# Difference attention with plain fp32 scores and values in place of split fp32r products

## The edit

The rotated queries and keys are summed on VectorE straight into a plain fp32 region, with no high and low part; the values are evicted once, by ScalarE, in plain fp32. The scores and the products with the values are one plain fp32 matmul each instead of three fp32r ones. The turned probabilities are copied once, by ScalarE, and the waits on the low parts become waits on that copy. Three waits on the rotation's low parts become waits on the rotated sum, and ScalarE waits for an earlier rotated sum before it writes a fifth and later tile of its ring.

```diff
-            sp.wait_ge(r_lo, 8)
+            sp.wait_ge(r_full, 8)
@@ ScalarE
-            def turned_hi(u, ready, done, out_sem):
-                h, q = divmod(u, TT)
-                act.wait_ge(ready, u + 1)
+            def d_keep_turned(w):
+
+                h, q = divmod(w, TT)
+                act.wait_ge(e_turned, w + 1)
                 if h >= 2:
-                    act.wait_ge(out_sem, h - 1)
-                act.copy(turned_unit(h, q, 0),
-                         bank[6 + u % 2][:, 0:(q + 1) * P].rearrange("p (k n) -> p k n", n=P)).then_inc(done, 1)
+                    act.wait_ge(e_out, h - 1)
+                act.copy(plain_unit(h % 2, q),
+                         bank[6 + w % 2][:, 0:(q + 1) * P].rearrange("p (k n) -> p k n", n=P)).then_inc(e_kept, 1)
...
-            def rope_hi(act, i):
-                act.wait_ge(r_full, i + 1)
-                act.copy(part[1][:, i, :], rope_c[:, i % 2, :]).then_inc(r_hi, 1)
...
             def rope_in(i):
 
                 act.wait_ge(acc_ready, RES["dqk"] + i + 1)
+                if i >= 4:
+                    act.wait_ge(r_full, i - 3)
...
             for i in range(TT):
                 act.wait_ge(acc_ready, RES["dv"] + i + 1)
-                act.activation(part[2][:, i, :], bank[(RES["dv"] + i) % BANKS][:], ACT.Identity,
-                               scale=r_col[:, TT + i:TT + i + 1]).then_inc(ev_hi, 1)
+                act.activation(over[2][:, i, :], bank[(RES["dv"] + i) % BANKS][:], ACT.Identity,
+                               scale=r_col[:, TT + i:TT + i + 1]).then_inc(acc_free, 1)
@@ VectorE
-            def values_lo(name, col, seen):
-                for i in range(TT):
-                    acc = result(RES[name] + i)
-                    dve.wait_ge(ev_hi, seen + i + 1)
-                    dve.scalar_tensor_tensor(part[2][:, 4 + i, :], acc[:], r_col[:, col + i:col + i + 1],
-                                             part[2][:, i, :].bitcast(F32), ALU.mult, ALU.subtract).then_inc(acc_free, 1)
...
-            def turned_lo(u, hi_sem, lo_sem):
-                h, q = divmod(u, TT)
-                dve.wait_ge(hi_sem, u + 1)
-                dve.tensor_tensor(turned_unit(h, q, 1),
-                                  bank[6 + u % 2][:, 0:(q + 1) * P].rearrange("p (k n) -> p k n", n=P),
-                                  turned_unit(h, q, 0).bitcast(F32), ALU.subtract).then_inc(lo_sem, 1)
...
-                dve.tensor_tensor(rope_c[:, i % 2, :], rope_c[:, i % 2, :], rope_s[:, i % 2, :], ALU.add).then_inc(r_full, 1)
-                dve.wait_ge(r_hi, i + 1)
-                dve.tensor_tensor(part[1][:, 8 + i, :], rope_c[:, i % 2, :], part[1][:, i, :].bitcast(F32), ALU.subtract).then_inc(r_lo, 1)
+                dve.tensor_tensor(over[1][:, i, :], rope_c[:, i % 2, :], rope_s[:, i % 2, :], ALU.add).then_inc(r_full, 1)
...
-            values_lo("dv", TT, 3 + 4)
@@ GpSimd
                 if i >= 2:
-                    pool.wait_ge(r_lo, i - 1)
+                    pool.wait_ge(r_full, i - 1)
@@ TensorE
-                if u >= 2:
-                    pe.wait_ge(lo_sem, u - 1)
+                if w >= 2:
+                    pe.wait_ge(e_kept, w - 1)
...
-                mm = split3(pe, bank[h % 2][:, k * P:], part[2][:, k, col:col + P], part[2][:, 4 + k, col:col + P],
-                            turned_keys(h, k, 0), turned_keys(h, k, 1), k == 0, k == TT - 1)
+                mm = pe.matmul(bank[h % 2][:, k * P:], over[2][:, k, P * h:P * (h + 1)], plain_keys(h % 2, k), start=k == 0, stop=k == TT - 1)
...
-                split3(pe, bank[4 + u % 2][:, 0:n], part[1][rows_, h, q * P:(q + 1) * P], part[1][rows_, 8 + h, q * P:(q + 1) * P],
-                       part[1][rows_, 4 + h, 0:n], part[1][rows_, 12 + h, 0:n], True, True).then_inc(e_score, 1)
+                pe.matmul(bank[4 + u % 2][:, 0:n], over[1][rows_, h, q * P:(q + 1) * P], over[1][rows_, 4 + h, 0:n],
+                          start=True, stop=True).then_inc(e_score, 1)
...
-            pe.wait_ge(r_lo, 8)
+            pe.wait_ge(r_full, 8)
```

More of the change, by code:

```diff
@@ L282, in build @@
         mv_raw = x[:, 4:8, :]
-        turned = part[2][:, 8:18, :].rearrange("p a b -> p (a b)").rearrange("p (s b n) -> p s b n", s=2, n=P)
         plain = over[2][:, 8:13, :].rearrange("p a b -> p (a b)").rearrange("p (b n) -> p b n", n=P)
@@ L298, in plain_keys @@
             return plain[:, first:first + TT - k, :].rearrange("p b n -> p (b n)")
[L300 to L308, removed]
         flat2 = part[2][:].rearrange("p a b -> p (a b)")
@@ L481, in build @@
         r_perm, r_cos = sem("rope_swapped"), sem("rope_cos_ready")
-        r_full, r_hi, r_lo = sem("rope_ready"), sem("rope_hi"), sem("rope_lo")
-        e_score, e_biased, e_exp, e_prob, e_turned, e_thi, e_tlo, e_out, e_sq, e_copied, e_stat, e_var, e_std, e_rec, e_bc, e_full, e_hi, e_lo = (
+        r_full = sem("rope_ready")
+        e_score, e_biased, e_exp, e_prob, e_turned, e_kept, e_out, e_sq, e_copied, e_stat, e_var, e_std, e_rec, e_bc, e_full, e_hi, e_lo = (
             sem("d_" + n) for n in ("scores_ready", "scores_masked", "exp_ready", "probs_ready", "probs_turned",
-                                    "turned_hi", "turned_lo", "out_ready", "sq_ready", "out_copied", "stat_added",
+                                    "turned_kept", "out_ready", "sq_ready", "out_copied", "stat_added",
                                     "variance_ready", "std_ready", "rstd_ready", "bc_ready", "normed", "normed_hi", "normed_lo"))
@@ L891, in _ @@
                     x_copy(i - 3)
-                if i >= 2:
-                    rope_hi(act, i - 2)
             for i in range(6, 8):
@@ L897, in _ @@
                     x_copy(7)
-                rope_hi(act, i)
                 split_hi(BLK["dv"] + i - 6 + AHEAD)
@@ L954, in _ @@
                 if 2 <= w < 4 * DH + 2:
-                    turned_hi(w - 2, e_turned, e_thi, e_out)
+                    d_keep_turned(w - 2)
                 if 10 <= w < 14:
@@ L1572, in _ @@
                     split_lo(BLK["mv"] + 3)
-                if 3 <= w < 4 * DH + 3:
-                    turned_lo(w - 3, e_thi, e_tlo)
                 if w >= 11 and (w - 11) % TT == 0:
@@ L2120, in a_spread_sums, with d_turn, d_weigh @@
                 mm.then_inc(a_spread, 1)
-            def turn_probs(u, probs, ready, lo_sem, done):
-                h, q = divmod(u, TT)
-                pe.wait_ge(ready, u + 1)
-                if u >= 2:
-                    pe.wait_ge(lo_sem, u - 1)
+            def d_turn(w):
+                h, q = divmod(w, TT)
+                pe.wait_ge(e_prob, w + 1)
+                if w >= 2:
+                    pe.wait_ge(e_kept, w - 1)
                 for k in range(q + 1):
                     place = k if h % 2 == 0 else q - k
-                    mm = pe.transpose(bank[6 + u % 2][:, place * P:(place + 1) * P], probs[:, k * P:(k + 1) * P], CI(C_IDENT))
-                mm.then_inc(done, 1)
-            def weigh_values(h, k, col, lo_sem, done, copied):
+                    mm = pe.transpose(bank[6 + w % 2][:, place * P:(place + 1) * P], d_p[:, 2 * w % 6, k * P:(k + 1) * P], CI(C_IDENT))
+                mm.then_inc(e_turned, 1)
+            def d_weigh(h, k):
                 if k == 0:
-                    pe.wait_ge(lo_sem, TT * (h + 1))
+                    pe.wait_ge(e_kept, TT * (h + 1))
                     if h >= 2:
-                        pe.wait_ge(copied, h - 1)
-                mm = split3(pe, bank[h % 2][:, k * P:], part[2][:, k, col:col + P], part[2][:, 4 + k, col:col + P],
-                            turned_keys(h, k, 0), turned_keys(h, k, 1), k == 0, k == TT - 1)
+                        pe.wait_ge(e_copied, h - 1)
+                mm = pe.matmul(bank[h % 2][:, k * P:], over[2][:, k, P * h:P * (h + 1)], plain_keys(h % 2, k), start=k == 0, stop=k == TT - 1)
                 if k == TT - 1:
-                    mm.then_inc(done, 1)
+                    mm.then_inc(e_out, 1)
             pe.wait_ge(h_rows_lo, 1)
@@ L2332, in _ @@
                 if 7 <= w < 4 * DH + 7:
-                    h, k = divmod(w - 7, TT)
-                    weigh_values(h, k, P * h, e_tlo, e_out, e_copied)
+                    d_weigh(*divmod(w - 7, TT))
                 if 2 <= w < 4 * DH + 2:
-                    turn_probs(w - 2, d_p[:, 2 * (w - 2) % 6, :], e_prob, e_tlo, e_turned)
+                    d_turn(w - 2)
                 if w % 2 == 0 or w >= 4 * DH:
```

## The computation

```python
dq = rope(dq.reshape(B, S, 2 * N_DIFF_HEADS, DIFF_HEAD_DIM), pos)
dk = rope(dk.reshape(B, S, 2 * N_DIFF_HEADS, DIFF_HEAD_DIM), pos)

def diff_attention(q, k, v, lam):
    S = q.shape[3]
    scale = DIFF_HEAD_DIM ** -0.5
    outs = []
    for blk in range(S // Q_BLOCK):
        lo, hi = blk * Q_BLOCK, (blk + 1) * Q_BLOCK
        qb = q[:, :, :, lo:hi]
        kb = k[:, :, :, :hi]
        s = jnp.einsum('bhcqd,bhckd->bhcqk', qb, kb).astype(jnp.float32) * scale
        mask = (lo + jnp.arange(Q_BLOCK))[:, None] >= jnp.arange(hi)[None, :]
        s = jnp.where(mask, s, -jnp.inf)
        p = jax.nn.softmax(s, axis=-1)
        p_diff = p[:, :, 0] - lam * p[:, :, 1]
        outs.append(jnp.einsum('bhqk,bhkv->bhqv', p_diff.astype(v.dtype), v[:, :, :hi]))
    return jnp.concatenate(outs, axis=2)
```

## Where the time went without the edit

| what | value |
|---|---|
| time, median of 3 runs | 1604.54 us (1604.24 to 1606.34) |
| the profiled execution | 1604.41 us, span 1602.6 us |
| PE busy | 1558.6 us, 97% of the span |
| DVE busy | 769.1 us, 48% |
| ACT busy | 578.5 us, 36% |
| chain that ended last | PE 88%, DVE 5%, ACT 3%, issue 2% |
| window 1039 to 1065 us: PE, DVE, ACT busy | 24.24, 21.74, 12.96 of 26 us |
| window 1065 to 1090 us: PE, DVE, ACT busy | 22.44, 22.18, 10.93 of 25 us |

### One profiled run, no edit

The page is one execution under the profiler, slowest core; times in us unless marked ns, Lnnn a source line. Parts: engine busy times, 40 slices in busy tenths (PEclk is TensorE's granted clock), DMA queues, the critical chain, the costliest instruction groups (busy, mean ns, idle before and its releaser), DMA issues.

```text
span 1602.6 us, 19321 instructions
## 1 busy us (share of the span) xinstructions
PE 1558.6 (97%) x7190; PEld 1260.2 (79%) x7190; DVE 769.1 (48%) x1125; ACT 578.5 (36%) x956; POOL 79.0 (5%) x66
## 2 busy tenths in 40 slices
PE   7999999999999899999999999999999999999998
PEld 5888888887866688888888878777777788888886
DVE  3444422456355564444323465687654643234424
ACT  6223221235136542222212364445634433123322
POOL 0000000002013110000000052100000000000000
PEclk8999999999999999999999999999999999999999
DMA  5333343334221233333333343321132332333332
GB/s 164 105 92 94 103 93 97 100 99 117 79 63 44 58 103 102 92 99 97 92 104 93 94 104 92 106 78 40 40 111 74 91 93 93 105 92 92 94 103 92
DMA packets 246026, 147.66 MB, mean 92 GB/s; under 512 B 17472, under 2 KB 230096, under 8 KB 245840
## 3 DMA queue, kind: packets, MB, share of 16 engines
q1 hardware_dynamic: 232896, 141.58, 29.9%
q10 hardware_dynamic: 13072, 5.31, 1.3%
HBM read 142.66 MB, written 4.21 MB: 92 GB/s over the span
## 4 chain that ended last, share of the span: by engine, by line
PE 88%; DVE 5%; ACT 3%; issue 2%; DMA 1%; SPq 0%; POOL 0%; DVEq 0%; ACTq 0%; POOLq 0%
PE bank L364 28%; PE bank L368 27%; PE bank L367 27%; DVE w_low L1136 1%; ACT w_high L611 1%; PE bank L2106 1%; PE bank L2093 0%; DMA w_raw<-in_ffn_w_up 0%; PE bank L2412 0%; PE bank L2011 0%; DVE d_s L1486 0%; DVE c_acc L1509 0%; PE bank L2197 0%; DMA w_raw<-in_w_out 0%; PE bank L2409 0%
## 5 line engine op out<-in xcount | busy, mean ns | idle before, releaser
L364 PE MATMUL bank<-region,w_high 128*128 128x512 f32 (+1 forms) x1484 | 587.0, 396 | 10.5 <-DVE w_low L1136 4.0
L368 PE MATMUL bank<-region,w_low 128*128 128x512 f32 (+1 forms) x1484 | 580.6, 391 | 0.0
L367 PE MATMUL bank<-region,w_high 128*128 128x512 f32 (+1 forms) x1484 | 580.0, 391 | 0.0
L1136 DVE TENSOR_TENSOR w_low<-w_raw,w_high 128x1024 fp32r<-128x1024 f32 (+1 forms) x259 | 335.7, 1303 | 153.8 <-ACT w_high L611 149.9
L611 ACT CAST w_high<-w_raw 128x1024 fp32r<-128x1024 f32 (+1 forms) x259 | 265.5, 1027 | 263.2 <-DMA w_raw<-in_ffn_w_down 107.3
L364 PEld LDWEIGHTS bank<-region,w_high 128*128 128x128 f32 (+1 forms) x1484 | 279.6, 188 | 74.7 <-DVE w_low L1136 9.4
L368 PEld LDWEIGHTS bank<-region,w_low 128*128 128x128 f32 (+1 forms) x1484 | 279.3, 188 | 60.7
L367 PEld LDWEIGHTS bank<-region,w_high 128*128 128x128 f32 (+1 forms) x1484 | 279.9, 189 | 57.5
L364 PE MATMUL bank<-w_high,region 128*128 128x512 f32 x416 | 167.3, 402 | 4.6 <-DVE w_low L1136 1.7
L368 PE MATMUL bank<-w_high,region 128*128 128x512 f32 x416 | 164.2, 395 | 0.0
L367 PE MATMUL bank<-w_low,region 128*128 128x512 f32 x416 | 164.2, 395 | 0.0
(11 more groups left out here) (270 smaller groups left out, 1213.8 us busy)
## 6 DMA issues: line engine op xcount, KB each, us to landing
w_raw<-in_ffn_w_down SPq DMA_DIRECT2D x48, 512.0 KB, 4.0
w_raw<-in_ffn_w_gate SPq DMA_DIRECT2D x44, 512.0 KB, 3.8
w_raw<-in_ffn_w_up SPq DMA_DIRECT2D x44, 512.0 KB, 3.8
w_raw<-in_w_in SPq DMA_DIRECT2D x40, 512.0 KB, 3.9
w_raw<-in_w_up SPq DMA_DIRECT2D x32, 512.0 KB, 4.0
w_raw<-in_w_down SPq DMA_DIRECT2D x32, 512.0 KB, 3.3
w_raw<-in_w_out SPq DMA_DIRECT2D x16, 512.0 KB, 3.8
region_f<-in_x SPq DMA_DIRECT2D x4, 512.0 KB, 6.6
```

Of the source, the lines that this page charges most:

```text
L364: mm = pe.matmul(out, a_hi, b_hi, start=start, stop=False)
L367: pe.matmul(out, a_hi, b_lo, start=False, stop=False)
L368: return pe.matmul(out, a_lo, b_hi, start=False, stop=stop)
L1136: last = dve.tensor_tensor(piece(w_low[b % RING]), piece(w_raw[b % RING]), piece(w_high[b % RING]).bitcast(F32), ALU.subtract)
```

## A guess before measuring

The prediction took TensorE to bound the stage, VectorE close behind. Waits and clock gain about 7 us, less 1.9 us of TensorE costs: about 5 us gained, 1599.5 us, between 1594.5 and 1606, with chance 0.7 for faster.

## Timing with the edit

Change in run time: -0.26%.

The changed kernel takes 1601.28 us (median of 19 runs), the kernel before, measured beside it, 1605.79 us: a ratio of 0.9974, 95% interval 0.9964 to 0.9984, so 2.6 to 5.8 us faster. The profiled execution of the changed kernel took a span of 1600.7 us, 1.9 us less than the one of before; single executions of either kernel scatter by more than that, so the stretches around the change tell more than the spans.

What follows compares the result with a forecast made beforehand.

Steps and rivals of the forecast that it cites:

- The rotation of queries and keys: Rotation stretch: the subtraction disappears, but TensorE is nearly full there, so at most half a microsecond was counted.
- TensorE's wait for the subtraction that made the low part of the turned probabilities: Difference attention: 3.9 us of waits for low parts of earlier turned probabilities, which disappear.
- the wait of 1.2 us for the low part of the values: First woven-in projection: 1.2 us waited for the low part of the values, which disappears.
- The waits: Rotation and attention: 5 of 5.6 us of TensorE's waits were expected to go, about 7 us gained with the clock.
- The clock: Behind the 2.3 us gap: matmuls at 1.2 GHz, granted clock 0.93; 0.07 of 25 us, about 1.8 us, should come back.
- The costs on TensorE: Values' products and scores in plain fp32 cost TensorE 1.9 us in all, taken off the 7 us gained.
- Plain products with the values: Products with the values: 2.15 to 2.3 us against 1.9 per head, about 1.4 us more in four heads.
- Plain score pairs: Scores: a pair of 512 columns takes 1.0 us against 0.89 in three products; about 0.5 us more in all.
- The narrow pairs: Narrow score pairs: a little cheaper in plain fp32, since three short products each pay their overhead.
- two passes of a plain product: TensorE: a plain product of 512 columns over 128 rows takes two passes, about 0.86 us, against 0.69 for three products.
- The way to the other side: Scores: plain products on two row halves don't overlap, 1.7 us per 512 pair, 6.4 us more; with values about 1606 us.

## Review

### Why the change gained 4 us: right in the sum, not in its terms

The forecast was 1599.5 us, about 5 us faster. Measured were 1601.28 us against 1605.79 us, 4.2 us by the ratio. The main cause is time taken off the two engines that feed TensorE. 16 subtractions less on VectorE are worth 2.3 to 2.6 us in the difference attention, as two runs that put them back show. 8 copies less on ScalarE go with 1.8 us in the rotation ahead of it. Dearer products on TensorE take part of this back. The two pieces are read from stretches between the same instructions.

**The rotation of queries and keys: 1.8 us, where at most half a microsecond was forecast.** This stretch went from 62.4 to 60.6 us in every kernel with plain scores and stayed at 62.4 us with plain values alone. The cause reads from ScalarE's timeline. Before the change:

```profile
1011.09 0.62 ACT L854 CAST region<-rope_c 128x512 fp32r<-128x512 f32 x1 [4.13 <-DVE rope_c L1459]
1011.61 1.04 ACT L611 CAST w_high<-w_raw 128x1024 fp32r<-128x1024 f32 x1
1012.56 0.59 ACT L883 ACTIVATE rope_y<-bank 128x512 f32<-128x512 f32 x1
```

and TensorE, which needed the bank that this last eviction frees:

```profile
1013.20 0.50 PE L364 MATMUL bank<-w_high,region 128*128 128x512 f32 x1 [1.08 <-ACT rope_y L883]
```

ScalarE stood 4.13 us for the rotated sum only to copy its high part, and the cast of a weight block and the eviction stood behind that in its order. Without the copy, ScalarE evicts as soon as the product is done (its idle time is now ended by TensorE), and the 1.4 us for which TensorE was idle in this stretch are gone; the profile names no wait for the other 0.4 us. In the changed kernel:

```profile
1009.87 0.60 ACT L870 ACTIVATE rope_y<-bank 128x512 f32<-128x512 f32 x1 [4.10 <-PE bank L356]
```

The forecast looked at VectorE's subtraction, which disappears together with the copy, and not at what ScalarE's high-part copy held up. VectorE was not what held TensorE here: its next low part in the kernel before itself stood for that cast. This is read from the traces; no run takes out the copy and leaves the subtraction.

```profile
1012.69 2.24 DVE L1136 TENSOR_TENSOR w_low<-w_raw,w_high 128x1024 fp32r<-128x1024 f32 x1 [0.25 <-ACT w_high L611]
```

**The difference attention itself: about 2.1 us.** Its stretch went from 82.3 to 78.7 us, but 1.5 of these 3.65 us are a clock that is not shown to be the change's own (below). TensorE's idle time in it fell by 3.3 us, from 6.1 to 2.8 us, and its busy time, with those 1.5 us taken off, grew by 1.2 us, from 74.8 to 75.9 us.

**Main cause there: VectorE's time.** The forecast put the gain on TensorE's wait for the subtraction that made the low part of the turned probabilities. With a subtraction of the same size put back, and TensorE waiting for it, the stretch grew from 78.7 to 81.3 us. With the same load put back and nobody waiting for it, it still grew to 81.0 us: 2.3 of the 2.6 us. VectorE was busy 66.1 of 82.3 us before and is busy 58.5 of 78.7 us now; with the load back and nobody waiting, TensorE waits for evictions of the projections woven in (1.6 us in all) instead. So with the load there, only some 0.3 us hang on who waits. Whether a wait for VectorE that costs it no time would also cost TensorE something was not tried. The kernel's times bear this out less sharply: against the kernel before, the ratio is 1.0003 (0.9987 to 1.0018) with the step waited for and 0.9989 (0.9979 to 0.9998) with nobody waiting; the first lies clear of the changed kernel's 0.9974 (0.9964 to 0.9984), the second overlaps it.

The rest of the 3.3 us fits the forecast: the wait of 1.2 us for the low part of the values became one of 0.4 us for ScalarE's eviction of them, and it stays 0.4 us in both kernels with the load put back.

**The waits: right in their sum, not in their places.** The forecast counted 3.9 us of waits for the low parts of the probabilities, 1.2 us for those of the values and at most half a microsecond in the rotation, 5.6 us in all, of which 5 were to go. What went is 3.3 us in the difference attention and 1.8 us in the rotation, 5.1 us. In the difference attention less went because the wait of 2.3 us was two waits in a row, and only the last releaser is named. VectorE before the change:

```profile
1081.80 1.23 DVE L1136 TENSOR_TENSOR w_low<-w_raw,w_high 128x1024 fp32r<-128x1024 f32 x1 [1.04 <-ACT w_high L611]
1082.94 0.55 DVE L1345 TENSOR_TENSOR region<-bank,region 128x384 fp32r<-128x384 f32 x1
```

TensorE was released by the subtraction at 1083.5 us, but the weight block that it needs right behind was ready only at 1083.0 us. With the subtraction gone, TensorE waits 1.45 us for that block, for which VectorE in turn stood 1.03 us until ScalarE had cast it:

```profile
1079.37 1.22 DVE L1120 TENSOR_TENSOR w_low<-w_raw,w_high 128x1024 fp32r<-128x1024 f32 x1 [1.03 <-ACT w_high L599]
```

**The clock was to give back 1.8 us; this isn't shown.** Behind the 2.3 us wait six matmuls and a pair of scores ran at 1.2 GHz in both profiles of the kernel before, which cost 1.5 us (six matmuls in 2.68 us against 1.56 us, the pair 1.31 against 0.90 us):

```profile
1083.64 0.30 PE L2130 MATMUL bank<-const,d_p 128*128 128x128 f32 x1 [2.27 <-DVE region L1345]
...
1084.10 0.63 PE L367 MATMUL bank<-w_low,region 128*128 128x512 f32 x1
1084.53 0.63 PE L368 MATMUL bank<-w_high,region 128*128 128x512 f32 x1
```

But a second profile of the changed kernel has such matmuls behind its 1.45 us wait, and its stretch is 80.2 instead of 78.7 us. The kernel with only the scores changed and the changed kernel with the waited-for subtraction put back had waits of 2.15 and 2.21 us there and no slow matmuls.

**The costs on TensorE were right in the sum, 1.9 us forecast and 2.0 us measured.** Plain products with the values take 9.4 instead of 8.5 us (forecast: 1.4 us more, measured 0.9). Plain score pairs take 12.0 us against 10.9 us in the kernel that kept the split scores and had plain values (forecast 0.5 us more, measured 1.1). The narrow pairs were to be cheaper; only those of 128 columns are (0.46 against 0.53 us). Part of the cost filled short waits: the stretch with the values alone changed was 0.8 us shorter than with both. What the forecast calls two passes of a plain product are its two records in the profile. The Trainium skill, FP8 and Floating Point Precision, TensorE Precision Notes, says that true fp32 makes four passes through the array; the trace agrees nearly, with 0.85 us for 512 columns against 0.23 us for one fp32r product, 3.7 times as much.

**The way to the other side did not come.** The forecast feared that plain products on the two halves of the rows run one after the other, 1.7 us for a pair of 512 columns, and gave about 1606 us for it (its own terms, 7 us gained against 1.4 and 6.4 us, make it 1605.3). A pair took 1.06 us. The Trainium skill, TensorEngine Tiling (Array Packing), Theoretical Speedup, gives up to 2 times for a dimension of 64 or less; here it was 1.6 times, if two such products in a row are estimated at twice 0.85 us.

**In the sum luck has a part.** The forecast was 5 us of waits and 1.8 us of clock less 1.9 us of costs. Measured are 5.1 us of waits, of which 1.3 us lie in the rotation beyond what was counted there, and 1.2 us of costs that remain in the stretch; the clock isn't shown. Without its clock term the forecast would have been 3.1 us, against 3.9 us by the stretches.

The parts add up. The scores' part gains 1.8 us in the rotation and loses 0.8 us in the score stretch, 1.0 us net. The values' part gains 80.8 (82.3 less the 1.5 us of slow clock) less 77.8, or 3.0 us. Together 3.9 us, the same as 143.2 less 139.3 us for the whole change. What each alone is worth in the kernel's time was not resolved by timing: the intervals are 0.9978 to 1.0004 for the scores alone and 0.9966 to 1.0005 for the values alone. The difference between 3.9 and 4.2 us is within the interval. The rest of the kernel varies by more: in two profiles of the changed kernel the rotation stretch, with only unchanged code ahead of it, began at 976.6 and at 972.1 us.

### What to carry to other kernels

When a product is made of split operands, count what the splitting costs on the engines that do it, in their order of work, beside the passes on TensorE: here plain fp32 costs TensorE 2.0 us more of matmuls and is still faster, since 16 subtractions left a VectorE that was 80% busy and 8 copies, for whose input ScalarE waited, no longer stand ahead of evictions that TensorE needs. Before a named wait is counted as gain, look at what TensorE needs next and when that was ready; a wait that disappears uncovers it. A load put back with nobody waiting for it shows whether an engine's time is enough to cost what was lost; that a handoff costs nothing needs the reverse run, which is missing here.

### What was not expected of the hardware

The same wait can be followed by the low clock or not: behind 1.45 us TensorE took 0.42 us for a product of 512 columns in one profile and 0.23 us in another of the same kernel. Two plain fp32 products on the two halves of the rows overlap, at 1.06 us for a pair of 512 columns against 0.91 us for a pair in three fp32r products each.
